# Gated long convolutions: the filter products on one engine, 1024 columns at a time

**Trace summary.** One profiled execution on the slowest core, in us unless ns is written; L12 is line 12 of the kernel. 1 busy time (PEld: TensorE's weight loads), 2 busy tenths in 40 slices (PEclk: granted clock), 3 DMA queues, 4 the chain that ended last, 5 costly groups with the idle time before them and its releaser, 6 DMA issues. The chain is left out here.

```text
span 2602.2 us, 37620 instructions
## 1 busy us (share of the span) xinstructions
PE 2358.5 (91%) x16466; PEld 1618.3 (62%) x16466; DVE 871.6 (33%) x1651; ACT 542.5 (21%) x1276; POOL 318.3 (12%) x363
## 2 busy tenths in 40 slices
PE   4999899869984999999999999998887799999998
PEld 2556555458873855555558999644543584444798
DVE  2125702167751332222221003233666532222111
ACT  2103611332212321111110002111551031111111
POOL 1000100037740000000001000000554200000000
PEclk9999899979996999999999999999798899999999
DMA  8341011000003111211104557411000222212354
GB/s 312 130 162 33 1 32 33 0 1 4 4 4 129 49 49 33 65 48 49 65 23 132 160 158 214 142 57 53 1 1 17 65 65 67 95 65 82 95 144 134
DMA packets 190534, 193.46 MB, mean 74 GB/s; under 512 B 4691, under 2 KB 174370, under 8 KB 190178
## 3 DMA queue, kind: packets, MB, share of 16 engines
q1 hardware_dynamic: 177506, 145.53, 18.4%
q0 software_dynamic: 11776, 42.27, 4.5%
q10 hardware_dynamic: 1088, 3.26, 0.3%
HBM read 188.94 MB, written 2.10 MB: 73 GB/s over the span
## 5 line engine op out<-in xcount | busy, mean ns | idle before, releaser
L1446 PE MATMUL banks<-mem 128*128 128x512 f32 x1312 | 618.1, 591 | 0.0
L1780 PE MATMUL banks<-mem 128*128 128x128 f32 x3520 | 404.0, 276 | 11.3 <-PEq L1369 9.9
L1780 PEld LDWEIGHTS banks<-mem 128*128 128x128 f32 x3520 | 399.3, 193 | 21.3 <-issue 20.0
L1446 PEld LDWEIGHTS banks<-mem 128*128 128x128 f32 x1312 | 247.9, 189 | 172.0 <-issue 153.2
L461 DVE SCALAR_TENSOR_TENSOR mem<-banks,mem 128x511 f32<-128x511 f32 (+1 forms) x168 | 106.0, 659 | 742.3 <-ACT mem L1517 325.4
L1449 PEld LDWEIGHTS banks<-mem 128*128 128x128 f32 x672 | 127.1, 189 | 161.9 <-issue 161.9
L1449 PE MATMUL banks<-mem 128*128 128x256 f32 x672 | 200.1, 378 | 0.0
L1865 PE MATMUL banks<-mem 128*128 128x512 f32 x400 | 191.4, 609 | 6.0 <-issue 6.0
L1515 ACT ACTIVATE mem<-banks,mem 128x512 f32<-128x512 f32 x88 | 60.7, 689 | 626.6 <-PE banks L1449 373.5
L1391 PE MATMUL banks<-mem 128*128 128x256 f32 x640 | 144.2, 386 | 14.5 <-PEq L715 11.1
L917 PE MATMUL banks<-mem 64*64 64x64 f32 x3840 | 128.0, 221 | 18.6 <-DVE mem L1193 11.4
(11 more groups left out here) (318 smaller groups left out, 2687.7 us busy)
## 6 DMA issues: line engine op xcount, KB each, us to landing
mem<-in_ffn_w_up SPq DMA_DIRECT2D x44, 1024.0 KB, 5.5
mem<-in_ffn_w_down SPq DMA_DIRECT2D x64, 704.0 KB, 6.5
mem<-in_w_mod POOLq DMA_DIRECT2D x40, 1024.0 KB, 7.6
mem<-in_ab_w_in SPq DMA_DIRECT2D x14, 1024.0 KB, 5.3
mem<-in_w_mod SPq DMA_DIRECT2D x8, 1024.0 KB, 14.7
mem<-in_cd_w_in SPq DMA_DIRECT2D x8, 1024.0 KB, 5.5
mem<-in_ab_w_out SPq DMA_DIRECT2D x4, 1024.0 KB, 9.1
mem<-in_cd_w_out SPq DMA_DIRECT2D x4, 1024.0 KB, 9.2
```

The lines of the kernel that those rows point to most:

```text
L1446: last = nc.tensor.matmul(c.ps[:, bank, :], w[:, k, :], ht[:, k, 0:N_X], start=k == 0, stop=k == KT - 1)
L1780: last = c.nc.tensor.matmul(c.ps[:, n % self.n_banks, 0:128], hidden[:, k, t * 128:(t + 1) * 128], w, start=k == 0, stop=k == FT - 1)
```

**Starting point.**

| what | before |
|---|---|
| median of 3 runs | 2605.94 us |
| the profiled execution's own time | 2604.04 us |
| its span in the profile | 2602.2 us |
| mean granted TensorE clock | 0.959 |
| TensorE (PE) busy | 2358.5 us, 91% |
| VectorE (DVE) busy | 871.6 us, 33% |
| ScalarE (ACT) busy | 542.5 us, 21% |
| GpSimd (POOL) busy | 318.3 us, 12% |

**Computes.**

```python
def fft_long_conv(z, kf):
    n = z.shape[1]
    zf = jnp.fft.rfft(z.astype(jnp.float32), n=2 * n, axis=1)
    return jnp.fft.irfft(zf * kf[None], n=2 * n, axis=1)[:, :n].astype(z.dtype)

def hyena(u, conv_w, kf, bias):
    v, x1, x2 = jnp.split(dwconv(u, conv_w), 3, axis=-1)
    z = v
    for o, gate in enumerate((x1, x2)):
        z = gate * (fft_long_conv(z, kf[:, o]) + z * bias[o])
    return z
```

**Patch.** All six tiles of a product are made by VectorE, each instruction covering the frequency and its mirror (2 x 512 columns). GpSimd keeps only the four products with the bias at the start. The buffers are laid out so that frequency and mirror lie side by side. The semaphore `spec_c`, on which ScalarE waits before it copies the next block's even transforms, is now raised after the last product and ahead of the four instructions that write the spectrum.

```diff
-        self.tmp = blocks(c.arena[:, 6144:6144 + 3584]) + blocks(c.arena[:, u + 2048:u + 4096])
+        two = lambda at: c.arena[:, at:at + 1024].rearrange("p (m n) -> p m n", m=2)
+        self.z = [two(6144), two(7168)]
+        self.products = [two(8192), two(u + 2048), two(u + 3072)]
...
-            for order in range(2):
-                for f in range(2):
-                    kern = lambda s, mirror: hy.kern[order][:, s, 2 * mirror + f, :]
-                    g = 2 * order + f
-                    pool.wait_ge(unfolded, 2 * g + 2)
-                    if g:
-                        pool.wait_ge(spec_done, g)
-                    tt(one_s, z(0, 0), kern(1, 0), ALU.mult)
-                    link(tt(part_s, z(1, 0), kern(0, 0), ALU.mult))
-                    tt(one_s, one_s, part_s, ALU.add)
-                    tt(other_s, z(0, 1), kern(1, 1), ALU.mult)
-                    tt(other_part_s, z(1, 1), kern(0, 1), ALU.mult).then_inc(spec_s, 1)
...
-                kern = lambda s, mirror: hy.kern[order][:, s, 2 * mirror + f, :]
+                kern = lambda s: hy.kern[order][:, s, f::2, :]
...
-                for mirror, total in enumerate((one, other)):
-                    v.tensor_tensor(total, z(0, mirror), kern(0, mirror), ALU.mult)
-                    link(v.tensor_tensor(part, z(1, mirror), kern(1, mirror), ALU.mult))
-                    link(v.tensor_tensor(total, total, part, ALU.subtract))
+                v.tensor_tensor(sums, hy.z[0], kern(0), ALU.mult)
+                link(v.tensor_tensor(parts, hy.z[1], kern(1), ALU.mult))
+                link(v.tensor_tensor(sums, sums, parts, ALU.subtract))
+                v.tensor_tensor(sums_s, hy.z[0], kern(1), ALU.mult)
+                link(v.tensor_tensor(parts, hy.z[1], kern(0), ALU.mult))
+                last = v.tensor_tensor(sums_s, sums_s, parts, ALU.add)
+                last.then_inc(spec_c, 1)
+                dve.wait_ge(spec_c, g + 1)
                 if order and f == 0:
                     dve.wait_ge(inverse, 4)
-                v.tensor_tensor(hy.spec[:, 0, f, :], one, other, ALU.add)
-                v.tensor_tensor(hy.spec[:, 0, 2 + f, :], one, other, ALU.subtract).then_inc(spec_c, 1)
-                dve.wait_ge(spec_s, g + 1)
-                link(v.tensor_tensor(other_s, other_s, other_part_s, ALU.add))
-                v.tensor_tensor(hy.spec[:, 1, f, :], one_s, other_s, ALU.subtract)
-                v.tensor_tensor(hy.spec[:, 1, 2 + f, :], one_s, other_s, ALU.add).then_inc(spec_done, 1)
+                v.tensor_tensor(hy.spec[:, 0, f, :], sums[:, 0], sums[:, 1], ALU.add)
+                v.tensor_tensor(hy.spec[:, 0, 2 + f, :], sums[:, 0], sums[:, 1], ALU.subtract)
+                v.tensor_tensor(hy.spec[:, 1, f, :], sums_s[:, 0], sums_s[:, 1], ALU.subtract)
+                v.tensor_tensor(hy.spec[:, 1, 2 + f, :], sums_s[:, 0], sums_s[:, 1], ALU.add).then_inc(spec_done, 1)
                 dve.wait_ge(spec_done, g + 1)
...
             for t in range(4):
                 dve.wait_ge(inverse, t + 1)
+                one = sums[:, t % 2]
...
                 dve.wait_ge(z_kept, k + 1)
+                one = sums[:, k % 2]
```

More of the change, by code:

```diff
@@ L3009, in convolutions @@
     u = cd_buffers(c)[7]
-    z = lambda s, mirror: hy.tmp[2 * s + mirror]
+    z = lambda s, mirror: hy.z[s][:, mirror]
+    sums, parts, sums_s = hy.products
     bank = lambda order, f: 4 * ((order + f) % 2)
-    one, part, other = hy.tmp[4:7]
-    one_s, part_s, other_s, other_part_s = hy.tmp[7:11]
     def tokens_of(k, t):
@@ L3019, in convolutions @@
     with st, nc.Block() as block:
[L3020 to L3023, removed]
+        names = ("back_in", "turned", "v_act", "v_dve", "product", "even_out", "unfolded", "spec_c", "spec_done",
+                 "inverse", "gated", "weighted", "z_turned", "z_kept", "chained")
+        back_in, turned, v_act, v_dve, product, even_out, unfolded, spec_c, spec_done, inverse, gated, weighted, \
+            z_turned, z_kept, chained = (sem(n) for n in names)
         @block.sync
@@ L3104, in _ @@
                         act.wait_ge(spec_c, g)
-                        act.wait_ge(spec_s, g)
                     for s in range(2):
@@ L3114, in _ @@
         def _(pool):
-            link = chain(pool, pool_chained)
             tt = nc.gpsimd.tensor_tensor
```

**After the run.** About level: a run takes 0.30% less time than it did.

| what | before | after |
|---|---|---|
| median, first comparison, 12 runs each | 2606.40 us | 2599.89 us (2589.75 to 2602.19) |
| ratio with 95% interval | | 0.9970 (0.9961 to 0.9978) |
| the profiled execution's own time | 2604.04 us | 2597.57 us |
| its span | 2602.2 us | 2595.8 us |
| mean granted TensorE clock | 0.959 | 0.957 |

The kernel is faster by 6.5 us (0.25%), or by 5.7 to 10.2 us as the interval has it. The forecast was 2594.5 us.

The account below looks back on a forecast made before the run. The prediction took TensorE to bound the kernel as a whole, but VectorE's unbroken work to set the pace in this stage. Four blocks 2.5 us shorter (10 us) plus 1.5 us of clock gave 2594.5 us, range 2590.5 to 2598.0 us.

Parts of the forecast that it names:

- The main cause of the outcome: In `multiply`: products are long because GpSimd runs beside VectorE; without it a block takes 9.8 us for 12.3, four times.
- The rival that the forecast named: In `multiply`: VectorE's 1.75 us comes of its operands; blocks grow some 7.5 us, time 2636 us; chance of slower 0.02.
- That the block lies on the path, one for one: In the four `multiply` blocks: VectorE works without a gap, so each microsecond saved moves all that follows; 10 us.
- The clock term: At two places on the path: TensorE may keep its high clock over shorter idle times; up to 2 us each, 1.5 counted.
- The second step that failed: Whole kernel: the stage's gain, 10 us from four blocks and 1.5 us of clock, reaches the time in full.

**Why the prediction missed its range.**

**The main cause of the outcome was forecast, and its size too.** The kernel got faster because GpSimd no longer works beside VectorE: the two hinder each other when both work on operands in SBUF. Before, VectorE's products of 512 columns took 1.75 us beside GpSimd and 0.69 us without it. With GpSimd out, the six products of 1024 columns took 1.23 us each, and one block, from its first product to the next block's first difference, fell from 12.34 us to 9.85; the forecast was 12.3 to 9.8. With GpSimd put to work on data that nobody reads and VectorE's instructions left as they are after the change, the products took 2.2 us, a block 14.80 us, and the kernel 2616.67 us. The Trainium skill, "SBUF — State Buffer", section "Who interferes with whom", says that a VectorE instruction with two SBUF inputs contends with a GpSimd instruction that reads SBUF; the 0.69 and 1.75 us agree.

**The rival that the forecast named fell.** It said that the 1.75 us come of VectorE's operands and not of GpSimd, so that six wide products would take 20 us. The six took 7.3 us, from the first one's start to the last one's end. Its price was also worked out too low: with the four writes of 2.5 us, 20 us of products make a block 10.2 us longer than 12.3, and not 7.5.

**Which part of the change did it.** Leaving GpSimd out did 2.1 of the 2.5 us a block, the width 0.4: with the same products in tiles of 512 columns and GpSimd out, each took 689 ns and a block 10.26 us.

**That the block lies on the path, one for one, held.** Take the stretch from the first transpose of the convolutions to the next stage's first drained product. With two extra products at the head of each block, so that it was as long as before (12.38 us) but free of GpSimd, the stretch was 107.35 us; it was 106.90 before and 97.13 and 97.12 in two traces after.

**The clock term was the step that failed inside the stage.** The forecast counted 1.5 us for TensorE keeping its high clock over shorter idle times; it was worth 0.2. At the gate, where VectorE waits for the first quarter of an inverse transform, it came: the wait was 2.15 us for 3.94, and TensorE had been idle 3.48 us in place of 5.22. But the last inverse transform, after 5.21 us idle, took 12.97 us where it had taken 12.22 after 7.21, and the next stage's first product 6.26 us for 5.42. The low clock cost 5.1 us before and 4.9 us after; at the full clock, with spare matmuls in the waits, the transform took 10.63 us. So a shorter idle time didn't mean a shorter stretch at 1.2 GHz. Nor was this chance: a second trace after has 12.95 and 6.25 us, and the kernel with blocks as long as before has 12.12 us (after 7.32 us idle) and 5.42. The Trainium skill, "TensorE: Matmul & The Clock Gate", Part 1, says that where the clock changes varies from run to run; at this transform the two traces after don't show it, they differ by 0.02 us.

**The second step that failed, and the larger one, was to carry the stage's gain to the median in full, with 4 us on either side.** With the stretch's 9.77 us in full the time would have been 2606.40 - 9.77 = 2596.6 us, inside the range; it was 2599.89. The stretch lost 9.77 us, the spans 6.4, the medians 6.5 and, in a second job, 5.3 (intervals 5.7 to 10.2 and 3.7 to 8.6 us). The two traces after agree within 0.01 us in the stretch, and differ by 6.2 us ahead of it, on code that was not changed; there the second has a granted clock of 0.89 and 0.91 in two windows (935 to 950 us, 1560 to 1580 us) where the first has 1.00. Its span, 2602.0 us, is that of the one trace before. Executions of one kernel after the change ran from 2589.75 to 2602.19 us, a width that a range of 2590.5 to 2598.0 took no account of; the three times at hand for the kernel before (2604.11 to 2607.48) had shown less.

**What stays open.** The clock outside the stage accounts for a part of the difference between single traces, up to 3.5 of the 6.2 us in the two windows named. Why both medians gained less than 9.8 us isn't shown. A loss common to all kernels with GpSimd out is not what the other kernels show: with the products 512 columns wide the median fell by 6.0 us and the stretch by 6.5, and with spare matmuls in the waits after the change by 13.5 and 12.9. With spare matmuls in both kernels' waits the change was worth 9.2 us (2601.30 against 2592.07). Outside the stretch, the traces of one job took 2497.1 us with GpSimd making its products, 2496.3 and 2497.4 us with GpSimd out, and 2497.7 us with GpSimd busy on data that nobody reads. Against this, the kernel with blocks as long as before and GpSimd out was 1.6 us over before (ratio 1.0006, 0.9997 to 1.0015), so a loss of one to three us outside the stage is not ruled out. Nor is the chip: the second trace after and that of the kernel with long blocks, which took 2504.9 and 2506.1 us outside the stretch, both come from one chip, the four traces just named from another. And it is not known why TensorE's idle time ahead of the next stage grew from 3.33 to 3.74 us. It goes with GpSimd having no products to make, and not with chance: it was 3.73 to 3.74 us in four traces with GpSimd out, 3.33 before and 3.29 with GpSimd busy on data that nobody reads; with spare matmuls, 2.02 us with GpSimd out and 1.61 in the kernel before.

**What to carry to other kernels.**

Before giving GpSimd a share of VectorE's work, compare a duration of VectorE's instruction alone with one beside GpSimd: here each of VectorE's instructions beside GpSimd paid about 1 us, so ten instructions on one engine, six of them of double width, took less time than eleven and five on two. If the two engines must run together, give VectorE few and wide instructions, since the loss was one of each instruction at both widths that were tried. And a saving of 10 us in a stage in which TensorE waits is a smaller one in a few medians: read it from the stage in two traces, and make the range of the whole at least as wide as the clock scatters elsewhere.

**What the runs showed of the hardware.**

- Beside GpSimd's products of 512 columns, VectorE's took 1.64 to 1.75 us at 512 columns (0.69 alone) and 2.17 to 2.29 us at 1024 (1.23 alone): 0.94 to 1.06 us more at either width. GpSimd's own took 1.27 us alone, 1.60 to 1.77 beside VectorE's 512 columns and 2.15 beside 1024. The starts of both engines fall into one rhythm, about 1.70 and 2.23 us long. Alone, VectorE's starts are 0.61 and 1.14 us apart and GpSimd's 1.23; their sums, 1.84 and 2.37, are only 0.14 us more than the rhythm. That fits taking turns, instruction by instruction. The Trainium skill, "SBUF — State Buffer", section "Terms", calls the port pair that the two engines share an exclusive lock held for the full instruction; the addition that doesn't grow with VectorE's width agrees.
- TensorE's clock was high for the inverse transform that the gate waits for after 3.48 us idle, in both traces after the change (7.13 us), and low for part of it after 3.89 us idle with the narrow products (8.83 us). It was low for part of the next stage's start after 2.02 us idle (first product drained after 5.42 us), but high there after 1.61 us (3.75 us).
- The same kernel on the same inputs reached the changed stage at 1963.6 us in one profiled execution and at 1969.8 us in another; the two may have run on different chips.
